# First two weight units in halves between four parts of x, in two open banks; later mem gains; gate sigmoids moved

## The chip, the cores and the metric

The program runs on all 8 cores of one Trainium2 chip. Each core takes 256 of the 2048 rows of the sequence, with 32 rows ahead of them that its convolutions reach back to, so every core does the same work on its own rows and reads all weights. The metric is the device time of the slowest core in microseconds, as a median over runs.

## What is computed

A decoder layer on `x` (1 x 2048 x 1024), all in float32. What matters here is its first part:

```
h = rms_norm(x, mix_pre_norm)
z = h @ w_in                       # 1024 -> 2176, 17 chunks of 128 columns
zp, za, zg, zb, zc, zx = split(z)
ya = pool_mixer(zp, maps, scale)
yb = conformer_conv(za, zg, ...)   # za * sigmoid(zg), 31 taps, layer norm, silu
yc = short_gated_conv(zb, zc, zx)  # zb * conv3(zc * zx)
x = x + rms_norm(concat(ya, yb, yc) @ w_out, mix_post_norm)
```

After it come cross-attention into `mem` (256 tokens, normalised and projected by `wk` and `wv`), and a gated feed-forward part with a convolution. The change touches neither.

## The kernel before, in words

**Products.** Each float32 operand is split into a high part (rounded to the format that TensorE multiplies, by ScalarE) and a low part (what is left, by a subtraction), and a product takes three matmuls: high by high, high by low, low by high (`products`, lines 1219 to 1221). Features lie on the partitions. A chunk of 128 output columns needs one weight unit (128 x 1024 values, 512 KB, 8 blocks of 128) and 24 matmuls into one PSUM bank of 512 columns. For the 17 chunks of `w_in`, called in0 to in16 here in the order of `Z_ORDER` (gate 0, conf 0, gate 1, conf 1, gate 2, conf 2, two pool chunks, then c, x, b three times), the moving side is `x` with its gain, up to 288 columns. The row factor of the norm (1/sqrt of the mean square) is applied afterwards, to what is in the bank.

**A weight unit's way.** SyncE's queue loads it into one of 7 raw buffers (`load`, L382); from unit 7 on a load waits until the buffer's unit has been subtracted. ScalarE makes the high part into one of 5 pair buffers (`weights_hi`, L448), once the chunk that used the pair buffer is done; `following(unit)` stands for the high half of the unit three after the one named. GpSimd makes the low part (L415). For units 0 and 1 it does the first half of the columns and VectorE the second (`second_half`, L816).

**The opening.** SyncE asks for unit 0 and the two halves of `x` at once, waits for the first half of `x`, asks for units 1 and 2, waits for the second, and asks for the parameters (`par`, L391), units 3 and 4, `mem`, the maps, unit 5 and so on. ScalarE makes the high halves of unit 0, then of x (8 pieces, L454), of unit 1, then squares x (L484) with unit 2's high half after the third; VectorE makes the low parts of x (L809) and adds up the squares (L829). TensorE does in0, in1, then `sum_x` (column sums of the squares, L1252), in2 and on. There is no work on TensorE ahead of in0.

**ScalarE's loop over in0 to in16** (an order written out by hand). At n = 0: unit 3's high half, the first guess of the root from `sum_x` (L465, L469), unit 4's high half, the table of the sigmoid, unit 5's high half, `mem_square` of mem's first two pieces (L494, each followed by its gain, L496) and the square of the factor (L518). At n = 1 to 6 one more piece of `mem` each. The three gates' sigmoids (L525) stand at the end of n = 1, 4 and 6. At n = 10 come the maps and the first pooled chunk's high half (L454), the latter after VectorE has pooled it.

**GpSimd** adds mem's squares after the low parts of units 4 to 10 (L424; after unit 4's it waits for mem's second square) and makes mem's low parts after those of units 10 to 17 (L434). **VectorE**, from the factor on: gate by factor (L869), conf by factor (L863), the sigmoid's product (L875, which frees the gate's bank), and then the 93 taps of the long convolution (L855), three chunks of 31, dealt out between all that follows: the pool chunks (L887 to L917, with `pooled_lo`, L807), the short convolutions and the k chunks (L976). Its order is fixed too.

**Banks.** Six of the eight banks take the jobs of this stage in turn (banks 6 and 7 are scratch), so in5 takes bank 0, which gate 0 held. A chunk's bank is free when its values have been taken over; for a pool chunk and a b chunk that is VectorE's last subtraction on it (L807).

Of the kernel before, what the change touches and what calls it, by code (L numbers as in the profile page):

```python
# [24 lines left out]
F32 = mybir.dt.float32  # L25
# [12 lines left out]
RAWS = 7  # L38
# [38 lines left out]
NCONST = C_IDENT + P  # L77
LINE = 16
X_GAINS = -(-KD // LINE) * LINE
X_HALF = X_GAINS + KD // 2 * W  # L80
NPARC = -(-(NPAR + NCONST) // LINE) * LINE


# [16 lines left out]
DOWN_JOBS = [(b, i) for b in range(TB) for i in range(len(DOWN_COLS[b]))]  # L100
GROUP = 3
SUM_AT = 4
SUM_X_AT = 2
SUM_ATT_AT = 6
SHARED = 2
SUM_MEM_AT = 15
MEM_ADD_AT, MEM_LO_AT = 3, 10
MEM_HI_AT = 5
GATE_AT, MAPS_AT, POOLED_AT, SCONV_AT = (1, 4, 6), 10, (10, 12), 15
MEAN_AT = 3  # L110
UNITS = [("in", c) for c in Z_ORDER] + [("k", c) for c in range(KD)] + [("v", 0, g) for g in range(KD // VG)] +\
        [("out", c) for c in range(KD)] + [("v", 1, g) for g in range(KD // VG)] + [("q", c) for c in range(KD)] +\
# [53 lines left out]
def build(nc, x, mem, par, maps, post, w_in, wk, wv, wq, wo, w_out, w_up, w_down, out):  # L166
    with ExitStack() as ctx:
# [102 lines left out]
            return parv[:, PAR_AT[name] + c:PAR_AT[name] + c + 1]  # L270


        x_in = [sem(f"x_in{i}") for i in range(2)]
# [92 lines left out]
        @block.sync  # L366
        def _(sp):
            def load(u):
                if u >= RAWS:
                    sp.wait_ge(lo_done, u - RAWS + 1)  # L370
                    if u - RAWS < SHARED:
                        sp.wait_ge(shared_lo, u - RAWS + 1)
                kind, *n = UNITS[u]
                if kind == "v":
                    src = wv[n[0] * (KD // VG) + n[1]]
                elif kind == "up":
                    src = w_up[2 * n[0] + n[1]]
                elif kind == "down":
                    src = w_down[n[0]]
                else:  # L380
                    src = source[kind][n[0]]
                sp.dma_start(raw[:, u % RAWS, :], src).then_inc(raw_in[u % RAWS], 16)  # L382

            load(0)
# [24 lines left out]
        def _(pool):  # L409
            nc.gpsimd.memset(ones[:, :], 1.0).then_inc(ones_set, 1)  # L410
            for u in range(len(UNITS)):

                pool.wait_ge(hi_done, u + 1)
                n = BLOCK // 2 if u < SHARED else BLOCK
                nc.gpsimd.tensor_tensor(pair[:, u % PAIRS, 1, 0:n], raw[:, u % RAWS, 0:n], pair[:, u % PAIRS, 0, 0:n].bitcast(F32),  # L415
                                        ALU.subtract).then_inc(lo_done, 1)
# [23 lines left out]
        def _(sc):  # L440
# [29 lines left out]
                                     bias=constv[:, C_EXP:C_EXP + 1]).then_inc(guess_ready, 1)  # L470


            tables(LN_SET)
            weights_hi(0)
            for k in range(KD):
                if k % (KD // 2) == 0:
                    sc.wait_ge(x_in[k // (KD // 2)], 16)
                hi("x", hs[:, 0, k, :], xs[:, k, :], x_gain[:, k:k + 1])
            weights_hi(1)
            for k in range(KD):  # L480
# [4 lines left out]
                if k == 2:  # L485
                    weights_hi(2)

            def mem_square(k):

# [2 lines left out]
                if k >= 4:  # L492
                    sc.wait_ge(mem_added, max(1, k - 4))
                nc.scalar.activation(squares[:, k % 4, 0:M], mem_raw[:, k, :], ACT.Square).then_inc(mem_squared, 1)  # L494
                sc.wait_ge(mem_squared, k + 1)
                nc.scalar.activation(mem_raw[:, k, :], mem_raw[:, k, :], ACT.Copy, scale=gain("mem_norm", k)).then_inc(mem_gained, 1)  # L496

# [6 lines left out]
                hi("mem", mem_s[:, 0, k, :], mem_raw[:, k, :])  # L504

            for n, c in enumerate(Z_ORDER):
                if n not in (1, 2):
                    following("in", c)
                if n == 0:
                    sc.wait_ge(par_in, 16)  # L510
                    root_guess("sum_x", D, W)
                    following("in", Z_ORDER[1])
                    tables(ACT.Sigmoid)
                    following("in", Z_ORDER[2])
                    mem_square(0)
                    mem_square(1)
                    sc.wait_ge(factor_made, 1)
                    nc.scalar.activation(factor2[:, :], factor[:, :], ACT.Square).then_inc(factor_squared, 1)  # L518
                if 2 <= n + 1 < KD:
                    mem_square(n + 1)  # L520
                if n in GATE_AT:
                    j = GATE_AT.index(n)
                    sc.wait_ge(gate_in, j + 1)
                    gate = bank(("in", Z_GATE + j))[:, 0:W]
                    nc.scalar.activation(gate, gate, ACT.Sigmoid).then_inc(gate_out, 1)  # L525
# [225 lines left out]
        def _(ve):  # L751
# [60 lines left out]
            def second_half(u):  # L812

                ve.wait_ge(hi_done, u + 1)
                half = slice(BLOCK // 2, BLOCK)
                nc.vector.tensor_tensor(pair[:, u, 1, half], raw[:, u, half], pair[:, u, 0, half].bitcast(F32), ALU.subtract)\  # L816
                    .then_inc(shared_lo, 1)


            second_half(0)  # L820
            ve.wait_ge(x_in[0], 16)
            for k in range(KD):
                lo("x", k, hs[:, 1, k, :], xs[:, k, :], hs[:, 0, k, :], x_gain[:, k:k + 1])
            second_half(1)
# [369 lines left out]
        def _(pe):  # L1194
# [14 lines left out]
            def split_ready(*unit):  # L1209
                u = unit_no[unit]  # L1210
                pe.wait_ge(lo_done, u + 1)
                if u < SHARED:
                    pe.wait_ge(shared_lo, u + 1)
# [41 lines left out]

            pe.wait_ge(ones_set, 1)
            z_first = lambda c: Z_FIRST[c]
            for n, c in enumerate(Z_ORDER):
# [4 lines left out]
                project("in", [(c,)], halves(hs), lo_ready["x"] if n == 0 else None, W, first=z_first)  # L1263
# [211 lines left out]
```

## Time and profile before

| what | value |
|---|---|
| median of 3 runs | 420.92 us (420.78 to 421.12) |
| the profiled execution | 419.73 us |
| its span on core 0, the slowest | 417.9 us |
| spans of the 8 cores | 416.0 to 417.9 us |
| granted clock of the cores | 0.995 to 0.997 |
| busy: PE, POOL, ACT, DVE | 94%, 73%, 59%, 52% |
| DMA | 69.16 MB, 165 GB/s on average |

The span is that of the instructions on the slowest core; 1.8 us of the profiled execution lie around it. PE is TensorE, DVE VectorE, ACT ScalarE, POOL GpSimd, and SPq SyncE's queue, which only issues DMAs here. Busy shares are means over the whole span; the change acts on its first tenth.

### The profile page before, as it was taken

To read this page: it belongs to the slowest core of one execution; us is meant where nothing else is said; L and a number is where in the kernel's file an instruction comes from. 1 tells how busy PE (TensorE), PEld (TensorE's weight loads), DVE (VectorE), ACT (ScalarE), POOL (GpSimd) and SP (SyncE) were. 2 spreads that over 40 slices of the span, in tenths; PEclk is the share of its full clock that TensorE was granted. 3 is DMA by queue.
4 is the path that set the end of the run, shared out by engine and by line. 5 is a ranking of instruction groups with operands and counts; after the bars stand their busy time and mean duration, and the time that the engine had idled before them with its cause. 6 is when DMAs were issued, how large, how long until landed. Compare 5 with 4: busy or idle time off the path is not lost.

```text
span 417.9 us, 7598 instructions; the slowest of 8 cores (416.0 to 417.9 us)
## 1 busy us (share of the span) xinstructions
PE 394.9 (94%) x2914; PEld 375.9 (90%) x2914; DVE 217.2 (52%) x553; ACT 247.1 (59%) x433; POOL 303.7 (73%) x144
## 2 busy tenths in 40 slices
PE   0999989989999999999999999999999999999994
PEld 0899989988899899999999899999999999888883
DVE  1539999977521962661148745544555447000007
ACT  4789536444796485571846886655666555533422
POOL 2479999997559299322962998888888884999830
PEclk9999999999999999999999999999999999999998
DMA  6996565776438457411460776555565563676002
GB/s 166 288 328 228 162 186 153 211 224 181 143 101 209 144 143 207 156 52 52 140 211 5 245 206 200 169 189 190 171 196 165 187 190 114 183 221 199 2 0 102
DMA packets 19332, 69.16 MB, mean 165 GB/s; under 512 B 2144, under 2 KB 2656, under 8 KB 19168
## 3 DMA queue, kind: packets, MB, share of 16 engines
q1 hardware_dynamic: 19296, 68.67, 53.8%
q8 instruction: 23, 0.38, 0.4%
q14 instruction: 13, 0.11, 0.1%
HBM read 67.62 MB, written 1.05 MB: 164 GB/s over the span
## 4 chain that ended last, share of the span: by engine, by line
PE 72%; DVE 16%; DMA 5%; ACT 3%; issue 2%; SPq 1%; DVEq 0%
PE bank L1219 23%; PE bank L1220 22%; PE bank L1221 22%; DVE bank L855 6%; DMA raw<-w_in 3%; DMA x_gained<-x 2%; PE bank L1206 1%; ACT pair L448 1%; DVE hs L809 1%; PE bank L1252 1%; PE bank L1338 1%; DVE bank L943 1%; DVE work L1165 1%; DVE ys L1024 1%; DVE bank L899 1%
## 5 line engine op out<-in xcount | busy, mean ns | idle before, releaser
L415 POOL TENSOR_TENSOR pair<-raw,pair 128x1024 fp32r<-128x1024 f32 (+1 forms) x123 | 292.7, 2401 | 94.8 <-ACT pair L448 94.5
L448 ACT ACTIVATE pair<-raw 128x1024 fp32r<-128x1024 f32 x123 | 129.7, 1058 | 101.1 <-PE bank L1221 94.3
L1219 PE MATMUL bank<-hs,pair 128*128 128x258 f32 (+3 forms) x552 | 159.8, 290 | 14.5 <-DVE hs L809 10.5
L1220 PE MATMUL bank<-hs,pair 128*128 128x258 f32 (+3 forms) x552 | 158.3, 287 | 0.0
L1221 PE MATMUL bank<-hs,pair 128*128 128x258 f32 (+3 forms) x552 | 157.6, 286 | 0.0
L1219 PEld LDWEIGHTS bank<-hs,pair 128*128 128x128 f32 x552 | 105.5, 191 | 16.6 <-issue 10.7
L1220 PEld LDWEIGHTS bank<-hs,pair 128*128 128x128 f32 x552 | 105.6, 191 | 0.1
L1221 PEld LDWEIGHTS bank<-hs,pair 128*128 128x128 f32 x552 | 105.6, 191 | 0.0
L1219 PE MATMUL bank<-split,pair 128*128 128x258 f32 (+1 forms) x192 | 54.5, 284 | 1.8 <-DVE split L807 1.8
L1221 PE MATMUL bank<-split,pair 128*128 128x258 f32 (+1 forms) x192 | 54.3, 283 | 0.0
L1220 PE MATMUL bank<-split,pair 128*128 128x258 f32 (+1 forms) x192 | 54.1, 282 | 0.0
L1219 PE MATMUL bank<-pair,split 128*128 128x512 f32 (+1 forms) x142 | 51.5, 363 | 0.3 <-DVE split L807 0.3
L1221 PE MATMUL bank<-pair,split 128*128 128x512 f32 (+1 forms) x142 | 51.1, 360 | 0.0
L1220 PE MATMUL bank<-pair,split 128*128 128x512 f32 (+1 forms) x142 | 51.0, 359 | 0.0
L1130 DVE TENSOR_TENSOR work<-bank,work 128x258 f32<-128x258 f32 x44 | 18.4, 426 | 53.0 <-PE bank L1221 52.2
L855 DVE SCALAR_TENSOR_TENSOR bank<-work,par_const,bank 128x258 f32<-128x258 f32 x84 | 38.4, 483 | 0.1
L1219 PEld LDWEIGHTS bank<-split,pair 128*128 128x128 f32 x192 | 36.2, 189 | 2.4 <-DVE split L807 2.2
L1140 DVE SCALAR_TENSOR_TENSOR bank<-work,par_const,bank 128x256 f32<-128x256 f32 x88 | 36.4, 482 | 0.5 <-ACT bank L686 0.5
L1220 PEld LDWEIGHTS bank<-split,pair 128*128 128x128 f32 x192 | 36.3, 189 | 0.0
L1221 PEld LDWEIGHTS bank<-split,pair 128*128 128x128 f32 x192 | 36.2, 189 | 0.0
L454 ACT ACTIVATE split<-bank 128x256 fp32r<-128x256 f32 (+1 forms) x59 | 22.0, 382 | 20.7 <-DVE bank L917 7.0
L1219 PEld LDWEIGHTS bank<-pair,split 128*128 128x128 f32 x142 | 26.7, 188 | 4.8 <-DVE split L807 0.5
(129 smaller groups left out, 419.7 us busy)
## 6 DMA issues: line engine op xcount, KB each, us to landing
raw<-w_up SPq DMA_DIRECT2D x44, 512.0 KB, 3.8
raw<-w_down SPq DMA_DIRECT2D x22, 512.0 KB, 3.8
raw<-w_in SPq DMA_DIRECT2D x17, 512.0 KB, 8.5
raw<-wk SPq DMA_DIRECT2D x8, 512.0 KB, 3.5
raw<-wv SPq DMA_DIRECT2D x8, 512.0 KB, 3.6
raw<-w_out SPq DMA_DIRECT2D x8, 512.0 KB, 4.4
raw<-wq SPq DMA_DIRECT2D x8, 512.0 KB, 4.1
raw<-wo SPq DMA_DIRECT2D x8, 512.0 KB, 4.3
```

What stands on the lines that cost most here:

```text
L415: nc.gpsimd.tensor_tensor(pair[:, u % PAIRS, 1, 0:n], raw[:, u % RAWS, 0:n], pair[:, u % PAIRS, 0, 0:n].bitcast(F32), ALU.subtract).then_i ...
L448: nc.scalar.activation(pair[:, u % PAIRS, 0, :], raw[:, u % RAWS, :], ACT.Copy).then_inc(hi_done, 1)
L454: nc.scalar.activation(dst, src, ACT.Copy, scale=scale).then_inc(hi_ready[name], 1)
L809: ins = nc.vector.scalar_tensor_tensor(dst, src, scale, high.bitcast(F32), ALU.mult, ALU.subtract)
L855: do(nc.vector.scalar_tensor_tensor(dst, src, w, sums[k % 2], ALU.mult, ALU.add))
L899: do(nc.vector.tensor_tensor(sums[rows, 2 * n - 1:n_all], sums[rows, 2 * n - 1:n_all], copy[rows, n - 1:n_all - n], ALU.add))
L943: do(nc.vector.scalar_tensor_tensor(sums, src, w, sums, ALU.mult, ALU.add))
L1130: nc.vector.tensor_tensor(uf[:, j % 2, e, :], bank(job)[:, 0:TE], factor[:, 0:TE], ALU.mult).then_inc(free(job), 1)
L1140: ins = nc.vector.scalar_tensor_tensor(cv(j)[:, e, :], uf[:, j % 2, e, k:k + T], gain("ffn_conv_w", k * 2 * KF + e * KF + j), cv(j)[:, e, ...
L1219: nc.tensor.matmul(dst, sh, mh, start=first, stop=False)
L1220: nc.tensor.matmul(dst, sh, ml, start=False, stop=False)
L1221: return nc.tensor.matmul(dst, sl, mh, start=False, stop=last)
```

## The change

`x` comes in four parts of two pieces, and units 0 and 1 in two halves of 512 columns (4 blocks) each. SyncE waits for none of them. TensorE opens the banks of in0 and in1 together: in0's first four blocks, in1's first four, in0's last four, in1's last four; in2 comes ahead of `sum_x`. The low parts of the units' first halves are VectorE's; of the second halves POOL does all for unit 0 and half for unit 1; units 2, 3 and 4 are shared half and half between POOL and VectorE. On ScalarE unit 3's high half moves into the squares of x and unit 4's ahead of the root's guess; the sigmoids stand right behind a high half at n = 0, 3 and 5; the gain of mem's piece k moves to n = k + 4. The order of loads behind unit 2 puts unit 5 ahead of `mem`.

```diff
-X_HALF = X_GAINS + KD // 2 * W
+X_PARTS = 4
+X_CUTS = [0] + [X_GAINS + KD * W * i // X_PARTS for i in range(1, X_PARTS + 1)]
...
-SUM_X_AT = 2
+SUM_X_AT = 3
...
-SHARED = 2
+HALF = BLOCK // 2
+POOL_COLS = {0: (HALF, BLOCK), 1: (HALF, BLOCK * 3 // 4), 2: (0, HALF), 3: (0, HALF), 4: (0, HALF)}
+SHARED = [1, 2, 3, 4]
...
-GATE_AT, MAPS_AT, POOLED_AT, SCONV_AT = (1, 4, 6), 10, (10, 12), 15
+MEM_GAIN_AT = 4
+GATE_AT, MAPS_AT, POOLED_AT, SCONV_AT = (0, 3, 5), 10, (10, 12), 15
...
-            load(0)
-            sp.dma_start(x_gained[:, 0:X_HALF], x[:, 0:X_HALF]).then_inc(x_in[0], 16)
-            sp.dma_start(x_gained[:, X_HALF:X_GAINS + KD * W], x[:, X_HALF:X_GAINS + KD * W]).then_inc(x_in[1], 16)
-            sp.wait_ge(x_in[0], 16)
-            load(1)
+            load_half(0, 0)
+            load_x(0)
+            load_x(1)
+            load_half(1, 0)
+            load_half(0, 1)
+            load_x(2)
+            load_x(3)
+            load_half(1, 1)
             load(2)
-            sp.wait_ge(x_in[1], 16)
             sp.dma_start(par_const[:, :], par).then_inc(par_in, 16)
-            for u in range(3, 5):
+            for u in range(3, 6):
                 load(u)
             sp.dma_start(mem_raw, mem).then_inc(mem_in, 16)
             sp.dma_start(maps_raw[:, :], maps).then_inc(maps_in, 16)
-            for u in range(5, len(UNITS)):
+            for u in range(6, len(UNITS)):
...
             tables(LN_SET)
+            half_hi(0, 0)
+            x_hi(0, KD // 2)
+            half_hi(1, 0)
+            half_hi(0, 1)
+            x_hi(KD // 2, KD)
+            half_hi(1, 1)
+            for k in range(KD):
+                if k in (2, 5):
+                    weights_hi(2 + k // 5)
+                x_square(k)
...
             for n, c in enumerate(Z_ORDER):
-                if n not in (1, 2):
+                if n > 2:
                     following("in", c)
                 if n == 0:
+                    following("in", Z_ORDER[1])
                     sc.wait_ge(par_in, 16)
                     root_guess("sum_x", D, W)
-                    following("in", Z_ORDER[1])
                     tables(ACT.Sigmoid)
                     following("in", Z_ORDER[2])
+                if n in GATE_AT:
...
+                if n == 0:
                     mem_square(0)
                     mem_square(1)
                     sc.wait_ge(factor_made, 1)
                     nc.scalar.activation(factor2[:, :], factor[:, :], ACT.Square).then_inc(factor_squared, 1)
                 if 2 <= n + 1 < KD:
                     mem_square(n + 1)
-                if n in GATE_AT:
...
+                if 0 <= n - MEM_GAIN_AT < KD:
+                    mem_gain(n - MEM_GAIN_AT)
                 if n == MAPS_AT:
...
+            weights_lo(0, 0, HALF, half_made, 1, half_lo)
+            x_lo(0, KD // 2)
+            weights_lo(1, 0, HALF, half_made, 2, half_lo)
+            x_lo(KD // 2, KD)
+            shared(1)
             for k in range(1, KD - 1):
+                if k in (2, 5):
+                    shared(2 + k // 5)
                 ve.wait_ge(x_squared, k + 1)
...
+            shared(4)
             rsqrt(factor[:, :], "sum_x", D, W)
...
+            banks = [filled(job, open_bank(job)) for job, _ in first_two]
+            for half in range(2):
+                for u, (job, f) in enumerate(first_two):
+                    if half:
+                        unit = split_ready(*job)
+                    else:
+                        pe.wait_ge(half_lo, u + 1)
...
+                    for k in range(half * KD // 2, (half + 1) * KD // 2):
...
             for n, c in enumerate(Z_ORDER):
+                if n < 2:
+                    continue
                 if n == SUM_X_AT:
                     column_sums("sum_x", [(x_total, x_added, KD - 2), (x_last, x_squared, KD)], W)
```

## Rows read from the trace of the kernel before

**Rows 1.** Waits of PE over the whole span: us in total, times, longest us.

```profile
PE bank L1219 <- DVE split L807: 3.2, 4, 1.4
PE bank L1219 <- POOL pair L415: 2.1, 3, 0.8
```

**Rows 2.** The chain that ended last: start us, us, what.

```profile
25.63 1.06 ACT pair L448
...
86.23 0.39 PE bank L1219
```

**Rows 3.** Spans of the cores, the line of core 1.

```profile
core 1: 416.2 us, clock 0.997
```

**Rows 4.** Timeline of core 1: SPq, ACT and DVE, one line of each.

```profile
9.71 0.33 SPq L391 DMA_DIRECT2D par_const<-par  x1
...
13.39 1.04 ACT L448 ACTIVATE pair<-raw 128x1024 fp32r<-128x1024 f32 x1
...
28.37 0.46 DVE L875 TENSOR_TENSOR work<-work,bank 128x288 f32<-128x288 f32 x1 [5.90 <-ACT bank L525]
```

**Rows 5.** Timeline of DVE on core 0: the sigmoid's product.

```profile
29.97 0.46 DVE L875 TENSOR_TENSOR work<-work,bank 128x288 f32<-128x288 f32 x1 [5.37 <-ACT bank L525]
```

**Rows 6.** Timeline of SPq on core 0: start us, us, queue, line, operation.

```profile
8.50 0.80 SPq L382 DMA_DIRECT2D raw<-w_in  x2
9.99 0.33 SPq L391 DMA_DIRECT2D par_const<-par  x1
```

**Rows 7.** Timeline of ACT; in brackets the idle time before and what ended it.

```profile
16.05 1.06 ACT L448 ACTIVATE pair<-raw 128x1024 fp32r<-128x1024 f32 x1 [0.46 <-DMA raw<-w_in]
...
21.06 0.50 ACT L465 ACTIVATE work<-bank,par_const 128x288 f32<-128x288 f32 x1 [0.84 <-PE bank L1252]
...
23.10 1.28 ACT L457 ACT_TABLE_LOAD   x1
...
27.03 0.51 ACT L496 ACTIVATE ys<-ys,par_const 128x256 f32<-128x256 f32 x1
...
43.74 1.06 ACT L448 ACTIVATE pair<-raw 128x1024 fp32r<-128x1024 f32 x1 [0.77 <-PE bank L1221]
...
46.39 0.39 ACT L454 ACTIVATE split<-bank 128x258 fp32r<-128x258 f32 x1 [1.28 <-DVE bank L917]
```

**Rows 8.** Timeline of PE: first and last matmul of in0, sum_x, in3, in4, in5.

```profile
9.82 0.58 PE L1219 MATMUL bank<-hs,pair 128*128 128x288 f32 x1 [9.82 <-DVE hs L809]
...
15.47 0.30 PE L1221 MATMUL bank<-hs,pair 128*128 128x288 f32 x1
...
19.83 1.14 PE L1252 MATMUL bank<-work,ones 128*128 128x288 f32 x4
...
23.97 0.29 PE L1219 MATMUL bank<-hs,pair 128*128 128x288 f32 x1
...
27.14 0.29 PE L1219 MATMUL bank<-hs,pair 128*128 128x288 f32 x1
...
31.17 0.37 PE L1219 MATMUL bank<-hs,pair 128*128 128x288 f32 x1 [0.69 <-POOL pair L415]
```

**Rows 9.** Timeline of DVE.

```profile
6.55 0.69 DVE L816 TENSOR_TENSOR pair<-raw,pair 128x512 fp32r<-128x512 f32 x1 [6.55 <-ACT pair L448]
...
23.78 0.47 DVE L869 TENSOR_TENSOR bank<-bank,work 128x288 f32<-128x288 f32 x1
...
47.52 0.43 DVE L807 TENSOR_TENSOR split<-bank,split 128x258 fp32r<-128x258 f32 x1
```

**Rows 10.** Timeline of POOL.

```profile
14.71 1.78 POOL L415 TENSOR_TENSOR pair<-raw,pair 128x512 fp32r<-128x512 f32 x1 [6.34 <-ACT pair L448]
...
27.92 0.74 POOL L424 TENSOR_TENSOR work<-work 128x256 f32<-128x256 f32 x1 [2.35 <-ACT work L494]
...
69.83 26.00 POOL L415 TENSOR_TENSOR pair<-raw,pair 128x1024 fp32r<-128x1024 f32 x11
```

**Rows 11.** DMA issues of the first 10 us: KB each, median us to landing.

```profile
par_const<-par SPq DMA_DIRECT2D x1, 232.0 KB, 6.8
```

More of the change, by code:

```diff
@@ L270, in gain @@
             return parv[:, PAR_AT[name] + c:PAR_AT[name] + c + 1]
-        x_in = [sem(f"x_in{i}") for i in range(2)]
+        x_in = [sem(f"x_in{i}") for i in range(X_PARTS)]
+        half_in, half_made, half_lo = [sem(f"half_in{u}") for u in range(2)], sem("half_made"), sem("half_lo")
         par_in, maps_in, mem_in = sem("par_in"), sem("maps_in"), sem("mem_in")
@@ L370, in load @@
                     sp.wait_ge(lo_done, u - RAWS + 1)
-                    if u - RAWS < SHARED:
-                        sp.wait_ge(shared_lo, u - RAWS + 1)
+                    if u - RAWS in SHARED:
+                        sp.wait_ge(shared_lo, SHARED.index(u - RAWS) + 1)
+                    if u - RAWS < 2:
+                        sp.wait_ge(half_lo, u - RAWS + 1)
                 kind, *n = UNITS[u]
@@ L382, in load, with load_half, load_x @@
                 sp.dma_start(raw[:, u % RAWS, :], src).then_inc(raw_in[u % RAWS], 16)
[L384 to L388 removed]
+            def load_half(u, i):
+                cols = slice(i * HALF, (i + 1) * HALF)
+                sp.dma_start(raw[:, u, cols], w_in[UNITS[u][1]][:, cols]).then_inc(raw_in[u] if i else half_in[u], 16)
+            def load_x(i):
+                cols = slice(X_CUTS[i], X_CUTS[i + 1])
+                sp.dma_start(x_gained[:, cols], x[:, cols]).then_inc(x_in[i], 16)
+            load_half(0, 0)
[6 more added lines that the diff above has]
+            load_half(1, 1)
             load(2)
[L390 removed]
             sp.dma_start(par_const[:, :], par).then_inc(par_in, 16)
[L392 removed]
+            for u in range(3, 6):
                 load(u)
@@ L413, in _ @@
                 pool.wait_ge(hi_done, u + 1)
-                n = BLOCK // 2 if u < SHARED else BLOCK
-                nc.gpsimd.tensor_tensor(pair[:, u % PAIRS, 1, 0:n], raw[:, u % RAWS, 0:n], pair[:, u % PAIRS, 0, 0:n].bitcast(F32),
+                cols = slice(*POOL_COLS.get(u, (0, BLOCK)))
+                nc.gpsimd.tensor_tensor(pair[:, u % PAIRS, 1, cols], raw[:, u % RAWS, cols], pair[:, u % PAIRS, 0, cols].bitcast(F32),
                                         ALU.subtract).then_inc(lo_done, 1)
@@ L470, in root_guess, with half_hi, x_hi, x_square @@
                                      bias=constv[:, C_EXP:C_EXP + 1]).then_inc(guess_ready, 1)
[L473 to L480, printed above, removed]
+            def half_hi(u, i):
+                sc.wait_ge(raw_in[u] if i else half_in[u], 16)
+                cols = slice(i * HALF, (i + 1) * HALF)
+                nc.scalar.activation(pair[:, u, 0, cols], raw[:, u, cols], ACT.Copy).then_inc(hi_done if i else half_made, 1)
+            def x_hi(first, last):
+                for k in range(first, last):
+                    if k % (KD // X_PARTS) == 0:
+                        sc.wait_ge(x_in[k // (KD // X_PARTS)], 16)
+                    hi("x", hs[:, 0, k, :], xs[:, k, :], x_gain[:, k:k + 1])
+            def x_square(k):
                 if 3 <= k < KD - 1:
@@ L506, in _ @@
             for n, c in enumerate(Z_ORDER):
-                if n not in (1, 2):
+                if n > 2:
                     following("in", c)
                 if n == 0:
+                    following("in", Z_ORDER[1])
                     sc.wait_ge(par_in, 16)
                     root_guess("sum_x", D, W)
-                    following("in", Z_ORDER[1])
                     tables(ACT.Sigmoid)
                     following("in", Z_ORDER[2])
+                if n in GATE_AT:
+                    j = GATE_AT.index(n)
+                    sc.wait_ge(gate_in, j + 1)
+                    gate = bank(("in", Z_GATE + j))[:, 0:W]
+                    nc.scalar.activation(gate, gate, ACT.Sigmoid).then_inc(gate_out, 1)
+                if n == 0:
                     mem_square(0)
@@ L810, in lo, with weights_lo, shared, x_lo @@
                 ins.then_inc(lo_ready[name], 1)
[L812 to L824, printed above, removed]
+            def weights_lo(u, first, last, made, count, signal):
+                ve.wait_ge(made, count)
+                cols = slice(first, last)
+                nc.vector.tensor_tensor(pair[:, u % PAIRS, 1, cols], raw[:, u % RAWS, cols], pair[:, u % PAIRS, 0, cols].bitcast(F32),
+                                        ALU.subtract).then_inc(signal, 1)
+            def shared(u):
+                first, last = POOL_COLS[u]
+                weights_lo(u, *((HALF, BLOCK) if first == 0 else (last, BLOCK)), hi_done, u + 1, shared_lo)
+            def x_lo(first, last):
+                for k in range(first, last):
+                    ve.wait_ge(x_in[k // (KD // X_PARTS)], 16)
+                    lo("x", k, hs[:, 1, k, :], xs[:, k, :], hs[:, 0, k, :], x_gain[:, k:k + 1])
+            weights_lo(0, 0, HALF, half_made, 1, half_lo)
[3 more added lines that the diff above has]
+            shared(1)
             for k in range(1, KD - 1):
+                if k in (2, 5):
+                    shared(2 + k // 5)
                 ve.wait_ge(x_squared, k + 1)
@@ L1211, in split_ready @@
                 pe.wait_ge(lo_done, u + 1)
-                if u < SHARED:
-                    pe.wait_ge(shared_lo, u + 1)
+                if u in SHARED:
+                    pe.wait_ge(shared_lo, SHARED.index(u) + 1)
                 return pair[:, u % PAIRS, 0, :], pair[:, u % PAIRS, 1, :]
@@ L1257, in _ @@
             z_first = lambda c: Z_FIRST[c]
+            first_two = [(("in", c), z_first(c)) for c in Z_ORDER[:2]]
+            banks = [filled(job, open_bank(job)) for job, _ in first_two]
[5 more added lines that the diff above has]
+                        pe.wait_ge(half_lo, u + 1)
+                        unit = pair[:, u, 0, :], pair[:, u, 1, :]
+                    for k in range(half * KD // 2, (half + 1) * KD // 2):
+                        if u == 0:
+                            pe.wait_ge(lo_ready["x"], k + 1)
+                        ins = products(banks[u][:, 0:W - f], block_of(unit, k), cut(halves(hs), every, k, slice(f, W)), k == 0, k == KD - 1)
+                    if half:
+                        ins.then_inc(job_done, 1)
             for n, c in enumerate(Z_ORDER):
+                if n < 2:
+                    continue
                 if n == SUM_X_AT:
@@ L1262, in _ @@
                     column_sums("sum_mem", [(total[:, 0:M], mem_added, KD - 1)], M)
-                project("in", [(c,)], halves(hs), lo_ready["x"] if n == 0 else None, W, first=z_first)
+                project("in", [(c,)], halves(hs), None, W, first=z_first)
             for c in range(KD):
```

8 lines of the change are left out of this document (2 added, 6 removed).

## The prediction, made before the change ran

> **What bounds the kernel now.** I read the waits of PE first, since PE is busy for 94% of the span. After its first matmul it waits little: VectorE's low parts hold it four times for 3.2 us, POOL's three times for 2.1 us [rows 1]. So the end moves by what the first matmuls and these waits give back. Then the chain of waits, for what stands behind them. It runs from the landing of unit 5 (its high half starts at 25.63) through ScalarE's mem squares and the first gate's sigmoid into VectorE's taps, and joins PE again only at k5, at 86.23, where PE had waited 1.4 us for VectorE [rows 1, 2]. The opening thus matters less as a start of PE than as a start of VectorE and POOL. The cores show it, as their weights land at different times: on core 1 the sigmoid's product (L875) starts at 28.37 instead of 29.97, 1.6 us earlier, and its span is 416.2 instead of 417.9 us, 1.7 us less [rows 3, 4, 5]. What VectorE and POOL gain around 28 us comes out at the end nearly whole.
>
> So the question is how much earlier each of three starts: VectorE's taps (L875), POOL's run from its first mem add, PE's units.
>
> **The loads.** Before, SyncE asks for units 1 and 2 only when the first half of x is in, at 8.50; the second half is in at 9.99, as the next request shows [rows 6]; unit 2 lands at 16.05, where ScalarE had waited for it [rows 7]. By then unit 0, x, units 1 and 2 have come, 2696 KB. After the change the same 2696 KB stand ahead of unit 2's landing, but all requested without a wait, so the queue doesn't run dry around 9 us. How soon is that? On core 1 unit 2's high half started 3.7 us after the end of x (9.71 to 13.39) without waiting for a DMA [rows 4], where core 0 took 6.1. Core 0's 9.99 plus 3.7 is 13.7; I take 14.0, as unbroken demand of all cores may slow each. Bounds: 16.0 (nothing gained) and 13.1 (earlier does not count, see PE below). The eight smaller requests cost SyncE's queue about 0.40 us each (two in 0.80) [rows 6], long ahead of their data.
>
> **TensorE's opening.** The first matmul came 1.3 us after half of x (8.50 to 9.82) [rows 6, 8]. It now needs half of unit 0 and a quarter of x, 552 KB instead of 1096; at the opening's pace these are in at about 5.7, so it comes at 7.0. In1's first blocks need unit 1's first half, 1096 KB, in at 8.5, then a half high part (0.6, estimated from 1.06 for a whole one) and VectorE's half (0.69) [rows 7, 9]: 9.95. Before, in0 took 23 steps from 9.82 to 15.47, 245 ns each, which for 288 columns is 1.2 GHz, while the profile grants the full clock; in3 took 3.17 us for 24 steps, 132 ns each, 2.4 GHz [rows 8]. The rise came after some 5.7 us of matmuls. The 24 matmuls of the first halves are therefore counted at the low level (end 12.8) and the 24 of the second at the high one: in0 and in1 end at 16.0, given their last low parts by 13.6.
>
> That is not what in2 waits for: unit 2 lands at 14.0, its high part ends at 15.06 (1.06), POOL's half takes 1.78 us beside VectorE's half (0.69), as in the row at 14.71 [rows 7, 9, 10], and PE follows 0.15 later, at 17.0. The halving thus buys POOL 0.6 us of a whole 2.4 (26.00 over 11) [rows 10], not half. The Trainium skill (SBUF — State Buffer, on the port pair that DVE and GpSimd share) says that a VectorE instruction with two SBUF inputs and a GpSimd one that reads SBUF block each other for whole instructions; by that POOL's half, some 1.25 alone as an estimate, would take 1.95 and the gain would be 0.2 less. The row has 1.78.
>
> **From in2 to the gate.** In2 ends at 20.2 (3.17), and `sum_x`, now behind it, starts there; before, 19.83 [rows 8]. The sums of x are held back by unit 3's high part among the squares: 744 KB behind unit 2, it lands some 2.7 us later by core 1's pace, its high part ends at 17.8, VectorE's half at 18.7 and two more sums of some 0.5 by 19.8, so they are next in line. ScalarE's guess follows 1.23 after the start of `sum_x` (21.06), the gate's product on VectorE 2.72 after that and 0.47 long [rows 7, 8, 9]: 24.6. Meanwhile ScalarE has the two guesses (to 22.4, unit 4's high part being ahead of them now), the table load (1.28), unit 5's high part (1.06) and then at 24.8 the sigmoid: L875 at 25.3 instead of 29.97, **4.7 us earlier** [rows 5]. ScalarE then squares two pieces of mem without their gains (0.51 each, moved) [rows 7] by 25.9, and POOL adds at 25.95 instead of 27.92, **2.0 earlier** [rows 10]. Mem itself comes behind unit 5 now; the bytes that were in by 25.6 are in by about 23.7, so it doesn't delay this, with 1.4 us to spare. From its add on POOL had no idle time up to the row at 69.83 and its eleven subtracts [rows 10], so all its units come 2.0 earlier, and in5, which waited 0.69 for it at 31.17 [rows 8], starts at 29.2.
>
> **What is late next.** VectorE's 4.7 doesn't last. Its low part of the first pooled chunk (47.52) needs ScalarE's high part (46.39), and this stands behind unit 13's, which waits for in8 on PE (43.74) [rows 7, 9]. In8 comes 2.0 earlier, so this runs from 41.75: high part, the gain that was moved there, maps, pooled chunk end at 43.9. VectorE waits there 1.3 us and is 3.6 ahead of before. At k5 VectorE therefore allows 3.6; PE allows 2.0 and the 1.4 of its wait [rows 1], 3.4 at least, and up to 4.2 with its earlier waits for VectorE, as far as POOL lets it have them. I take 3.6. Beyond k5 PE works as before and VectorE waits for PE.
>
> Short form: the gain is 17.6 less the landing of unit 2. The profiled execution of 419.73 becomes 416.1 (span 414.3). The median lies 1.2 us above that execution; the same 3.6 off 420.92 give 417.3.
>
> Costed at nothing: the two extra activations of the halves (ScalarE waits for DMA there), VectorE's halves of units 2 to 4 (it waits for squares of x), two open banks (six are free), the later sigmoids (VectorE asks for the second at 27.5, ScalarE is there at 27.9, and two taps and conf 1 lie between). Without that cover each would cost its 0.4 to 0.7 us on VectorE's start.
>
> **Rivals.**
> 1. The queue does not gain: memory is as busy as before and unit 2 lands at 16.0. For it: core 0's loads trail core 1's [rows 4, 6], and only part of that is the wait at 8.50. Against: no request waits any more. The gain is 1.6, 419.3.
> 2. ScalarE gets past n = 10 in time, or VectorE makes up for it, and PE's own bound holds at k5: 4.2, 416.7. For it: VectorE's start is 4.7 earlier. Against: the wait for in8 is in the code's order.
> 3. TensorE's clock stays at 1.2 GHz through the second halves, because its opening is broken by waits for parts of x, which in0 was not. In1 ends at 18.7, in2 starts 1.75 later: gain 1.8, 419.1. The unbroken stretch from 9.95 speaks against.
> 4. Slower: the cut transfers don't overlap. If each of the eight pieces costs its 0.40 on top and the pace stays at that of the first half of x (584 KB in 3.0 us, unit 0 having landed at about 5.5, as VectorE's start at 6.55 shows [rows 9]), unit 2 lands at 8.5 + 8.2 + 3.2 = 19.9 and the kernel is 2.3 slower, 423.2; it decides at 17.6. Against: `par` (232 KB, 1.9 KB rows), asked for at 9.99 behind unit 2, landed 6.8 later [rows 6, 11], only 0.7 us after unit 2. The Trainium skill (DMA: Bandwidth & Descriptors, on bandwidth) speaks for this rival: it wants transfers of 1 MiB, and its table rises from 0.95 us at 64 KB to 6.15 at 1 MB, which makes an estimated 2 us of each 256 KB piece and puts unit 2 beyond 20. By the row of `par`, small pieces in a queue overlap.
>
> **How the numbers follow.** Forecast 0.48, rivals in order 0.18, 0.13, 0.07, 0.09, the rest 0.05. A measurement of this kernel tells about 0.2% (0.84 us) from no change. Faster by more than that is 0.83 (forecast and rivals 1 to 3, less 0.03 of rival 1 whose loads come later still), within it 0.08, slower 0.09. The predicted time is the forecast's, 417.3. The range goes from 416.4 (unit 2 at 13.1: 4.5) to 420.0 (rival 1 with 0.7 more lost), which leaves out rival 4 and the rest.
>
> **What would show it.** First matmul near 7.0; unit 2's high half near 14.0; in2 near 17.0, after POOL; `sum_x` near 20.2; L875 near 25.3; POOL's first mem add near 26.0; in5 near 29.2, still after POOL; VectorE waiting over 1 us for ScalarE ahead of its first pooled low part; k5 near 82.6 with little or no wait. It is wrong if unit 2's high half starts after 16, if matmuls of in2 are 240 ns apart, or if PE meets new waits between 30 and 86.

## The result, and the profile after

The changed kernel takes 417.82 us (417.37 to 418.17, 4 runs), the kernel before 421.02 us (420.78 to 421.8, 4 runs): ratio 0.992, interval 0.9908 to 0.9932, 3.2 us less. The profiled execution took 417.77 us, with a span of 416.0 us on core 4, now the slowest; its counterpart of before was at 419.73 and 417.9 us. So the median fell by 3.2 us and the profiled pair by 2.0. Both numbers are needed below. Executions of 430 us and more, in which cores of a die ran at a much lower clock, are left out of every figure here.

PE on core 4 after the change (L1267 was L1219, L1300 was L1252), to be read beside [rows 8]; start, length, and in brackets the idle time before:

```profile
7.35 0.58 PE L1267 MATMUL bank<-hs,pair 128*128 128x288 f32 x1 [7.35 <-DVE hs L845]
...
13.34 0.37 PE L1267 MATMUL bank<-hs,pair 128*128 128x288 f32 x1 [0.38 <-DVE hs L845]
...
15.87 0.40 PE L1267 MATMUL bank<-hs,pair 128*128 128x288 f32 x1 [0.28 <-POOL pair L432]
...
18.66 0.40 PE L1267 MATMUL bank<-hs,pair 128*128 128x288 f32 x1 [0.94 <-POOL pair L432]
...
21.93 1.14 PE L1300 MATMUL bank<-work,ones 128*128 128x288 f32 x4
...
30.82 0.37 PE L1267 MATMUL bank<-hs,pair 128*128 128x288 f32 x1 [1.40 <-POOL pair L432]
...
84.19 0.39 PE L1267 MATMUL bank<-split,pair 128*128 128x256 f32 x1 [0.64 <-DVE split L843]
```

The first matmul comes at 7.35 instead of 9.82. Yet in2 starts at 18.66, after POOL, and `sum_x` at 21.93, where it was at 19.83; in5, at 30.82, is 0.35 earlier than before. The wait for VectorE at k5 (84.19) shrank from 1.4 to 0.64. ACT (L465 was L448, L552 the sigmoid, L471 at 45.03 the first pooled chunk), beside [rows 7]:

```profile
15.68 1.06 ACT L465 ACTIVATE pair<-raw 128x1024 fp32r<-128x1024 f32 x1 [0.29 <-DMA raw<-w_in]
...
25.52 1.06 ACT L465 ACTIVATE pair<-raw 128x1024 fp32r<-128x1024 f32 x1
...
26.49 0.39 ACT L552 ACTIVATE bank<-bank 128x288 f32<-128x288 f32 x1
...
43.36 1.06 ACT L465 ACTIVATE pair<-raw 128x1024 fp32r<-128x1024 f32 x1 [1.10 <-PE bank L1269]
...
45.03 0.36 ACT L471 ACTIVATE split<-bank 128x258 fp32r<-128x258 f32 x1
```

Unit 2's high half waits for the DMA until 15.68; on core 0 of before it was 16.05. Unit 5's is at 25.52, no longer held by a DMA. VectorE (L923 was L875, L843 was L807), beside [rows 5, 9], and POOL (L432 was L415, L441 was L424), beside [rows 10]:

```profile
26.99 0.45 DVE L923 TENSOR_TENSOR work<-work,bank 128x288 f32<-128x288 f32 x1 [0.27 <-ACT bank L552]
...
45.50 0.43 DVE L843 TENSOR_TENSOR split<-bank,split 128x258 fp32r<-128x258 f32 x1 [1.21 <-ACT split L471]
```

```profile
11.37 1.29 POOL L432 TENSOR_TENSOR pair<-raw,pair 128x512 fp32r<-128x512 f32 x1 [10.43 <-ACT pair L493]
...
16.82 1.78 POOL L432 TENSOR_TENSOR pair<-raw,pair 128x512 fp32r<-128x512 f32 x1 [1.01 <-ACT pair L465]
...
27.60 0.74 POOL L441 TENSOR_TENSOR work<-work 128x256 f32<-128x256 f32 x1 [4.54 <-ACT work L525]
...
28.30 2.37 POOL L432 TENSOR_TENSOR pair<-raw,pair 128x1024 fp32r<-128x1024 f32 x1
```

The sigmoid's product starts 3.0 earlier (26.99 for 29.97), the first pooled low part only 2.0 (45.50 for 47.52), after 1.21 of waiting for ScalarE; POOL's first mem add 0.3 earlier, after 4.54 idle. The chain of waits of the whole span (start, length, what) ties these together:

```profile
5.19 10.47 DMA raw<-w_in
...
15.68 1.07 ACT pair L465
...
16.82 1.79 POOL pair L432
...
18.66 0.40 PE bank L1267
...
22.10 0.99 PE bank L1300 x4
...
27.60 0.74 POOL work L441
...
28.34 2.34 POOL pair L432
...
30.82 0.37 PE bank L1267
...
43.36 1.06 ACT pair L465
...
45.50 0.43 DVE split L843
```

Unit 2's landing, its low part on POOL, in2, `sum_x`, ScalarE's mem squares, POOL's add and unit 5, in5, then in8 with unit 13's high half at 43.36, and from there VectorE's taps up to k5.

### The profile page after: what moved, and what is told of

The parts are those of the page before. It is cut to its first block, busy times and chain, and to the rows that moved or that the text cites. A ratio compares the mean times of both kernels' runs of the same rounds, so it can differ in the third digit from the quotient of the medians.

```text
span 416.0 us, 7621 instructions; the slowest of 8 cores (414.7 to 416.0 us)
## 1 busy us (share of the span) xinstructions
PE 395.7 (95%) x2914; PEld 375.6 (90%) x2914; DVE 219.7 (53%) x557; ACT 246.6 (59%) x435; POOL 300.1 (72%) x144
## 4 chain that ended last, share of the span: by engine, by line
PE 76%; DVE 14%; ACT 3%; DMA 3%; issue 2%; POOL 1%; SPq 1%; DVEq 0%; ACTq 0%
PE bank L1267 24%; PE bank L1268 24%; PE bank L1269 24%; DVE bank L903 4%; DMA raw<-w_in 3%; PE bank L1254 1%; PE bank L1300 1%; DVE hs L845 1%; ACT pair L465 1%; POOL pair L432 1%; PE bank L1403 1%; DVE bank L991 1%; DVE work L1213 1%; DVE ys L1072 1%; DVE split L843 1%
## 5 line engine op out<-in xcount | busy, mean ns | idle before, releaser
L432 POOL TENSOR_TENSOR pair<-raw,pair 128x1024 fp32r<-128x1024 f32 (+1 forms) x123 | 289.8, 2379 | 94.2 <-ACT pair L465 81.3
L465 ACT ACTIVATE pair<-raw 128x1024 fp32r<-128x1024 f32 x121 | 127.6, 1058 | 99.0 <-PE bank L1269 98.7
L1267 PE MATMUL bank<-hs,pair 128*128 128x258 f32 (+3 forms) x552 | 160.1, 290 | 12.9 <-DVE hs L845 8.4
L1267 PEld LDWEIGHTS bank<-hs,pair 128*128 128x128 f32 x552 | 105.2, 191 | 16.0 <-issue 10.9
L1267 PE MATMUL bank<-split,pair 128*128 128x258 f32 (+1 forms) x192 | 54.6, 284 | 0.6 <-DVE split L843 0.6
L1267 PE MATMUL bank<-pair,split 128*128 128x512 f32 (+1 forms) x142 | 51.5, 363 | 0.4 <-DVE split L843 0.4
L1267 PEld LDWEIGHTS bank<-split,pair 128*128 128x128 f32 x192 | 36.2, 189 | 1.3 <-DVE split L843 0.8
L843 DVE TENSOR_TENSOR split<-bank,split 128x256 fp32r<-128x256 f32 (+1 forms) x59 | 24.4, 419 | 12.8 <-ACT split L471 11.9
L1267 PEld LDWEIGHTS bank<-pair,split 128*128 128x128 f32 x142 | 26.7, 188 | 4.8 <-DVE split L843 0.5
```

What stands on the lines that cost most here:

```text
L432: nc.gpsimd.tensor_tensor(pair[:, u % PAIRS, 1, cols], raw[:, u % RAWS, cols], pair[:, u % PAIRS, 0, cols].bitcast(F32), ALU.subtract).the ...
L465: nc.scalar.activation(pair[:, u % PAIRS, 0, :], raw[:, u % RAWS, :], ACT.Copy).then_inc(hi_done, 1)
L843: ins = nc.vector.tensor_tensor(dst, src, high.bitcast(F32), ALU.subtract)
L1267: nc.tensor.matmul(dst, sh, mh, start=first, stop=False)
```

## The experiments

Each ran beside the kernel before on one chip; its medians were 420.44 us for the first four, 420.67 for the late part alone, the opening alone, the changed kernel again and the last one, and 420.4 for the other four, so ratios are compared. By its ratio the changed kernel stands near 417.1 us beside the first four.

**Parameters ahead of unit 2.**

```diff
-            load(2)
             sp.dma_start(par_const[:, :], par).then_inc(par_in, 16)
+            load(2)
```

> The parameters (232 KB) are loaded ahead of unit 2 instead of behind it. Theory A (the landing of unit 2 sets the end, one for one): unit 2's high half starts some 0.7 us later on every core (14.3 to 15.7 now), in2, L923 (the sigmoid's product) and the end too: 418.5 us, 0.7 more than the 417.8 of the changed kernel, ratio to the kernel before about 0.994. Rival B (the start of TensorE, at 7.35 on the slowest core, is what gave the time): the first matmul doesn't move, so 417.8 us.

419.35 us, ratio 0.997 (0.9959 to 0.9981): 2 us lost, more than either theory. Unit 2's high half started at 14.90 to 15.92 on the cores, only some 0.3 us later on average. But on the slowest core PE then waited 2.09 us for POOL, and the windows of the profile (the first number after the engines is PEclk) show what followed:

```profile
16.00:18.00 2.00, 0.81 (x7) 0.57 (x5) 0.98 (x2) 1.62 (x3) 0.94 (x1) 1.00 1.05 332
18.00:19.50 1.50, 0.61 (x2) 0.61 (x3) 0.99 (x3) 1.39 (x3) 0.84 (x1) 0.80 1.00 369
19.50:21.00 1.50, 1.50 (x8) 1.50 (x8) 1.36 (x3) 1.50 (x4) 1.42 (x1) 0.50 0.96 326
21.00:23.00 2.00, 2.00 (x12) 2.00 (x12) 0.84 (x2) 0.45 (x1) 1.84 (x2) 0.67 1.04 337
```

The granted clock falls to half and in2 takes 4.8 us (18.89 to 23.70) instead of 3.3. A core's mean clock tells of it: cores that kept theirs have 0.995 or more, those with the fall 0.991 to 0.994. The three such cores here have spans of 417.0 to 417.8 us, the others 415.3 to 416.2. On these others theory A holds: span and start of unit 2's high half lie as far apart as in the changed kernel (the table at the end of this section). So a good part of the median's loss is the fallen clock: five of the six executions have such a core, and the one without took 418.22 us.

**In0 before in1.**

```diff
-            for half in range(2):
-                for u, (job, f) in enumerate(first_two):
+            for u, (job, f) in enumerate(first_two):
+                for half in range(2):
```

> In0 is finished before in1 starts; all else stays. Theory A1 (unit 2 sets the start of in2 and the clock rises during in0 in spite of its waits): in0 ends near 15.2, in1 takes 3.2 us, in2 still starts near 18.7, so 417.8 us, no change, and the two open banks as such are worth nothing. Theory A2 (the break of 3 us in in0, while it waits for the second half of unit 0 and the third part of x, keeps TensorE at 240 ns a matmul): in1 ends at 21.2, in2 starts 2.5 later, 420.3 us.

419.34 us, 0.9974 (0.9962 to 0.9986), near A2. In0 breaks off for 3.23 us until 13.27, and `sum_x` comes at 23.95:

```profile
6.82 0.58 PE L1267 MATMUL bank<-hs,pair 128*128 128x288 f32 x1 [6.82 <-DVE hs L845]
...
13.27 0.58 PE L1267 MATMUL bank<-hs,pair 128*128 128x288 f32 x1 [3.23 <-DVE hs L845]
...
23.95 1.14 PE L1300 MATMUL bank<-work,ones 128*128 128x288 f32 x4
```

The matmuls stay 240 ns apart until 19.17, half-way through in1. On four cores in0 breaks off for 1.8 to 3.2 us, and these have the spans of 417.1 to 418.1 us; the other four, with 0.8 to 1.6, have 414.4 to 415.6. So the two open banks are worth about 2 us to this opening: in1's first blocks are the work that fills in0's wait.

**Sigmoids back.** `GATE_AT = (1, 4, 6)`.

> The three sigmoids stand where they stood before the change (n = 1, 4, 6). Theory A (VectorE's earlier start is lost again at the first pooled chunk, where it waits 1.2 us for ScalarE): the sigmoid's product starts 1.3 to 1.7 later, VectorE's wait at the first pooled low part shrinks to about nothing, POOL's first mem add comes 0.3 earlier, and the time is 417.8 to 418.2 us. Rival B (the sigmoids' place is a main part of the gain): 1.3 to 1.7 later at the end too, 419.1 to 419.5 us.

416.9 us, 0.9922 (0.9908 to 0.9935): theory A. The product starts at 27.26 on the slowest core (unit 2 came at 15.01 there), and the wait at the first pooled low part is down to 0.17:

```profile
27.26 0.46 DVE L923 TENSOR_TENSOR work<-work,bank 128x288 f32<-128x288 f32 x1 [1.22 <-ACT bank L552]
...
44.53 0.43 DVE L843 TENSOR_TENSOR split<-bank,split 128x258 fp32r<-128x258 f32 x1 [0.17 <-ACT split L471]
```

The later place of the sigmoids costs what VectorE would have waited anyway. Set against the start of unit 2 on each core, it even gains 0.3 us (the table below), which the medians can't tell from nothing.

**Mem's adds one unit later.** `MEM_ADD_AT = 4`.

> GpSimd adds mem's squares after the low parts of units 5 to 11 instead of 4 to 10, so that unit 5's low part doesn't stand behind the first add. Theory A (POOL's idle time ahead of its first mem add, 4.5 us, is on the path by way of unit 5's low part, in5, in8 and the pooled chunk): unit 5's low part starts near 26.6 instead of 28.3, in5 starts without a wait near 29.5 instead of 30.8, and the time falls by 1.2 us to 416.6. Rival B (VectorE or TensorE bind elsewhere): 417.8 us.

416.56 us, 0.9907 (0.9892 to 0.9922); the spans are 412.9 to 414.3 us. Unit 5's low part starts at 26.21, PE no longer waits ahead of in5, and VectorE's first pooled low part stands at 43.67 without a wait. The direction and the places are those of theory A; its 1.2 us lies within what the interval allows beside the change's 0.992, as does half of it. The table below settles the size in the traces: 1.3 to 1.4 us at a given start of unit 2.

**The late part alone**, on the kernel before: sigmoids, gains and the order of unit 5 and mem as in the change.

```diff
-GATE_AT, MAPS_AT, POOLED_AT, SCONV_AT = (1, 4, 6), 10, (10, 12), 15
+GATE_AT, MAPS_AT, POOLED_AT, SCONV_AT = (0, 3, 5), 10, (10, 12), 15
...
+                if 0 <= n - 4 < KD:
+                    mem_gain(n - 4)
...
-            for u in range(3, 5):
+            for u in range(3, 6):
                 load(u)
```

> The kernel before with the late part of the change alone: unit 5 loaded ahead of mem, the sigmoids at n = 0, 3 and 5 behind a high half, mem's gains four steps later; the opening as before. Theory A (unit 2 lands hardly earlier after the change, so what counts is the order of work behind sum_x): unit 5's high part near 24.4 instead of 25.6, the sigmoid's product near 26 instead of 30, POOL's first add near 27 instead of 27.9, VectorE held at the first pooled chunk as in the changed kernel, the time 2.0 to 2.4 us under the kernel before, ratio 0.9945. Rival B (the opening gives the time): less than 0.5 us, ratio 0.999 to 1.0.

418.62 us, 0.995 (0.9932 to 0.9969): theory A's size, and on the six cores that kept their clock the product starts at 24.2 to 26.3. The six executions fall into two groups: 417.66, 417.78 and 417.82 us, and 419.42, 419.44 and 419.77 us. In each of the second group two or three cores have a mean clock of 0.991 or 0.992; in the first none is below 0.995. The profiled one is of the second, and its slowest core shows where: ahead of in1, which waited for unit 1.

```profile
17.39 0.40 PE L1224 MATMUL bank<-hs,pair 128*128 128x288 f32 x1 [1.87 <-POOL pair L415]
```

```profile
16.00:18.00 2.00, 0.61 (x4) 0.62 (x5) 1.27 (x4) 2.00 (x5) 1.81 (x2) 1.00 0.86 259
18.00:20.00 2.00, 2.00 (x11) 2.00 (x10) 1.60 (x4) 1.67 (x5) 1.91 (x1) 0.51 1.01 371
20.00:22.00 2.00, 2.00 (x12) 2.00 (x11) 0.00 (x0) 0.56 (x1) 1.37 (x1) 0.63 1.12 346
```

Core 1 ends at 417.6 us. A wait alone doesn't do it: core 7 of the same execution waited longer, kept its clock at 1.00 and ends at 415.8.

```profile
16.94 0.40 PE L1224 MATMUL bank<-hs,pair 128*128 128x288 f32 x1 [2.08 <-POOL pair L415]
```

Its unit 2 starts 0.46 earlier (15.93 for 16.39), so the fall cost core 1 about 1.3 us.

**The opening alone**: the changed kernel with sigmoids, gains and load order put back.

```diff
-GATE_AT, MAPS_AT, POOLED_AT, SCONV_AT = (0, 3, 5), 10, (10, 12), 15
+GATE_AT, MAPS_AT, POOLED_AT, SCONV_AT = (1, 4, 6), 10, (10, 12), 15
...
-            for u in range(3, 6):
+            for u in range(3, 5):
                 load(u)
```

> The changed kernel with the late part undone: sigmoids back at n = 1, 4 and 6 behind the squares, each gain right behind its square, unit 5 loaded behind mem; the opening of the change stays. Theory A: sum_x comes later than before (22 instead of 19.8), unit 5's high part near 25.5, POOL's first add near 28, the sigmoid's product near 30, so the time is that of the kernel before within 0.7 us, ratio 0.998 to 1.001. Rival B: the opening gives 2 us or more, ratio 0.995 or less.

419.46 us, 0.9971 (0.9961 to 0.998), 1.2 us less than before: between the theories. The trace goes as A says (product at 29.69, first mem add at 27.64), and its span, 417.7, is that of the profiled execution of before, 417.9. The 1.2 us appear only against the median of before. TensorE's clock explains little of them. Of 55 executions of before that ran beside the experiments, 32 have a core whose mean clock is 0.994 or less, and their median is 420.51 us; the 23 without one have 420.34. What differs is how far the cores lie apart: on this chip the slowest core's span has a median of 418.7 us before, with 417.5 as the mean of all cores, and 417.7 with 416.9 for the opening alone. In the trace of before ScalarE waits for the load of unit 5 on every core (0.15 to 1.91 us), and each core's span is 392.2 to 392.4 us more than the time at which that unit's high half starts (23.74 to 25.63). In the opening alone no core waits for this load. That its scatter makes the slow cores of before is likely; the executions without a trace don't show it.

**The changed kernel again.**

> The changed kernel as it is, beside the others on one chip. Every theory expects the ratio of before, 0.992, and the order of events of its first profile: unit 2's high half between 14.3 and 15.7 on the cores, the sigmoid's product between 25.6 and 27.0, VectorE's wait of 1.2 us at the first pooled chunk.

417.63 us, 0.9923 (0.991 to 0.9936). The order of events is the same, with VectorE's wait at 1.2 us on every core; unit 2's high half starts between 13.90 and 15.12, up to 0.4 earlier than expected. On core 0 the opening was broken by a wait for VectorE:

```profile
11.13 0.61 PE L1267 MATMUL bank<-hs,pair 128*128 128x288 f32 x1 [0.91 <-DVE pair L852]
```

There the matmuls stayed 240 ns apart until 15.85, `sum_x` followed the start of unit 2's high half by 7.05 us instead of 6.25, and the core's end came some 0.7 us late.

**A fill ahead of in1, on the late part alone.** `FILL` gets `("in", Z_ORDER[1]): 16`.

> The late part alone on the old opening, as before, and 16 matmuls on constants ahead of in1, some 0.9 us at the high clock, while TensorE waits for unit 1. Theory A (what the new opening adds to the late part is that TensorE no longer waits 1.9 us there, after which its clock falls to half on single cores): no core's mean clock falls below 0.995, all executions lie at the better ones of the late part alone (417.7 to 417.8), ratio to the kernel before 0.992 to 0.993, as the whole change. Rival B (the opening gives 1.2 us by starting in2 and the gate earlier): the fill changes nothing or costs up to 0.9, ratio 0.995 to 0.997.

420.11 us, 0.9991 (0.9983 to 1.0). No core's clock fell in eleven executions, as theory A has it, but its time was missed: the 16 products on float32 constants ran as 32 matmuls and took 3.73 us, not 0.9, which delayed in1. Of the 23 executions of before on the same chip 11 have such a core. That keeping TensorE busy keeps its clock is shown; that a well-sized fill would bring the late part to 417.7 was not tried.

**A fill ahead of in0, on the changed kernel.** `FILL` gets `("in", Z_ORDER[0]): 48`.

> The changed kernel with 48 matmuls on constants ahead of in0 (5.1 us at the low clock, done before x comes), so that the clock is up at the first real matmul. Theory A (in2 waits for unit 2 whatever happens before): the first halves take half the time, TensorE waits longer after them, in2 starts where it did, 417.6 us; more, up to 419.5, where the longer wait ahead of in2 takes the clock down. Rival B (the opening at 1.2 GHz costs): the 24 matmuls at 240 ns cost 2.6 us, 415.0 us.

420.17 us, 0.9998 (0.9989 to 1.0007). Mis-sized in the same way: 96 matmuls until 14.7.

```profile
1.00 13.68 PE L1254 MATMUL bank<-ones 128*128 128x128 f32 x96 [1.00 <-POOL ones L427]
...
24.03 1.14 PE L1300 MATMUL bank<-work,ones 128*128 128x288 f32 x4
```

It says nothing of a short fill, but something else: the first real matmul came 7 us later (14.43) and `sum_x` only 2.1, the end some 3 by the ratios. So about 5 us of a later start are made up ahead of in2, in part because all 48 matmuls of in0 and in1 then ran 132 ns apart.

**Low parts of units 2 to 4 on POOL alone.** `SHARED = [1]`, `POOL_COLS` for units 0 and 1 only.

> The changed kernel, with the low parts of units 2, 3 and 4 made by POOL alone (2.4 us each). Theory A (POOL's half of unit 2, 1.78 us beside VectorE's, is on the path to in2): in2 starts 0.6 later, the end 0.6 later, 418.2 us, ratio 0.9935; up to 2 us more where TensorE's wait of then 1.5 us takes its clock down. Rival B (the two engines hold each other up so far that sharing gives nothing): 417.6 us, ratio 0.992.

418.21 us, 0.9958 (0.9942 to 0.9974). The size is A's upper end, and made of two: three executions at 417.5 to 417.9 us without a fallen clock, three at 418.5 to 419.8 with one. In the trace, where no clock fell, the cost at a given start of unit 2 is 0.4 to 0.7 us, A's 0.6.

**Unit 5 behind mem.**

> The changed kernel with unit 5 loaded behind mem and the maps, as before the change. Theory A (unit 5 then lands near 25, just where its high part is wanted at 25.0 to 25.5): 0 to 0.4 us more, ratio 0.992 to 0.993. Rival B (the order of these loads is what lets the sigmoid run early): unit 5 is waited for by 1 us or more, ratio 0.9945.

417.49 us, 0.9933 (0.9921 to 0.9945), theory A: on the slowest core unit 5's high half starts at 25.13, without waiting for its load.

**Unit 5's high half ahead of the root's guess, with mem's adds later.**

```diff
-MEM_ADD_AT, MEM_LO_AT = 3, 10
+MEM_ADD_AT, MEM_LO_AT = 4, 10
...
                     following("in", Z_ORDER[1])
+                    following("in", Z_ORDER[2])
                     sc.wait_ge(par_in, 16)
                     root_guess("sum_x", D, W)
                     tables(ACT.Sigmoid)
-                    following("in", Z_ORDER[2])
```

> The changed kernel with mem's squares added after units 5 to 11, and in addition unit 5's high part ahead of the root's guess, in ScalarE's idle time of 2 us. If VectorE's start bounds the kernel once POOL is free (theory A), the sigmoid's product comes 1.06 earlier, near 25.5, and TensorE loses its last wait at k5, 0.3 us; what is left are TensorE's waits for POOL at in11 and in12, 1.3 us. The time is 0.3 to 0.6 us less than with the adds moved alone, ratio to the kernel before 0.9885 to 0.9895. Rival B (TensorE alone bounds it then): the same as with the adds moved, 0.990.

416.03 us, 0.9883 (0.9868 to 0.9897), the best version here, 4.6 us under the kernel before and clear of the change's interval. Against the adds moved alone nothing is shown: the intervals overlap, and by the table they lie some 0.1 us apart, near rival B. The product came at 26.25, not 25.5, since the sigmoid then waits 0.88 us for the gate's values; PE still waits 0.40 for VectorE at k5 and 0.60 and 0.64 for POOL at in11 and in12.

**Each core's span, less the start of unit 2's high half on it.** In the runs of this table, other than the kernel before, whose end follows the load of unit 5, this is nearly one figure for all cores that kept their clock. So it tells what the code costs apart from when the loads land.

| run | clock kept, us | clock fallen, us |
|---|---|---|
| kernel before | 401.4 to 403.1 | |
| opening alone | 402.2 to 402.3 | |
| late part alone | 399.7 to 399.9 | 401.2 to 401.3 |
| changed kernel | 400.3 to 400.5 | |
| changed kernel again (without core 0, 401.2) | 400.4 to 400.5 | |
| parameters ahead | 400.4 to 400.6 | 401.8 to 402.0 |
| sigmoids back | 400.0 to 400.3 | |
| unit 5 behind mem | 400.3 to 400.6 | |
| low parts on POOL alone | 400.8 to 401.1 | |
| adds later | 398.9 to 399.1 | |
| unit 5 first, adds later | 398.8 to 399.2 | |

The opening alone and the sigmoids back differ only in the gains of mem and in the order of unit 5 and mem. That order is worth nothing here (unit 5 behind mem), so the later gains bring some 2.2 us. With them ScalarE reaches unit 6's high half 12.7 us after unit 2's and not 14.9 (first line the opening alone, core 3, unit 2 at 15.51; second the sigmoids back, core 0, unit 2 at 15.01).

```profile
30.37 1.04 ACT L465 ACTIVATE pair<-raw 128x1024 fp32r<-128x1024 f32 x1
```

```profile
27.71 1.05 ACT L465 ACTIVATE pair<-raw 128x1024 fp32r<-128x1024 f32 x1
```

## Why the prediction was right, and where it was not

The forecast was 417.3 us, 3.6 less; the median fell by 3.2, inside the range. That the two lie so close is in part luck: the landing of unit 2 missed by 1.7 us, the profiled pair moved by only 2.0, and the rest of the median's fall has a source that the forecast didn't have. Its steps:

*Loads: missed.* Unit 2 was to land at 14.0; its high half starts between 14.29 and 15.68 on the cores, at 15.68 on the slowest. I took the dry queue of core 0 for lost time. But the cores that had been quick are now later: core 3's high half of unit 2 starts at 15.26 after 13.16, core 1's at 14.29 after 13.39. Averaged over the eight cores it is 15.06 after 14.62. What one core left unused others had taken; that they share the memory is the likely cause, and no run here takes the cores apart. This is rival 1, priced at 1.6 us, and the profiled pair moved nearly as it says. Against the measured landing the short form holds, and on every core: 17.6 off the 417.9 of before puts a core's span 400.3 us above the start of unit 2's high half, and the eight cores have 400.3 to 400.5.

*The path behind unit 2: right.* POOL's half took 1.78 us, in2 followed 0.06 after, `sum_x` 3.3 later; product, mem add and in5 are each 1.6 to 1.7 later than forecast, as unit 2 was. The wait of VectorE for ScalarE at the first pooled chunk was forecast at 1.3 us and is 1.21; the experiment with the sigmoids put back shows that it swallowed their earlier place. The prediction has the gains only as terms in ScalarE's order; the table above makes them the part that gives the time. On sharing the port, POOL's 512 columns took 1.29 us alone (11.37) and 1.78 beside VectorE's (16.82). Of VectorE's 0.69 us POOL thus loses 0.49. By the rule of the Trainium skill (SBUF — State Buffer, shared port pair), where the later one waits for the whole instruction, it would lose an estimated 0.64, as it started 0.05 later (16.82 after 16.77); the trace has less.

*What the prediction left out:* the rest of the median's 3.2 us. It took the 1.2 us between the profiled execution of before and the median as fixed. But that execution, at 419.73 us, was quicker than all 55 beside the experiments (419.75 to 422.45, median 420.45), and the change shrinks that distance: its profiled execution is at its median. The late part alone gives 2.1 us, and 2.9 in executions without a fallen clock; the opening alone gives 1.2, and in the profiled pair 0.2. So the order of work behind `sum_x` brings most of the time. The opening costs some 0.6 us at a given start of unit 2 (400.4 against 399.8 for the late part alone), and gives it back in two ways: the cores lie closer together, and with the late part no clock falls, in none of eight executions of the changed kernel, where the late part alone has falls in three of six. The prediction saw the clock as a risk of the new opening only. How the 1.2 us divide between loads that scatter less and anything else stays open.

*Rivals.* The fourth asked for transfers that don't overlap and unit 2 near 20; by the estimate from the table of the Trainium skill (DMA: Bandwidth & Descriptors, Bandwidth) the pieces would put it beyond 20. It came at 15.68, so the cut pieces did overlap. The third, a broken opening that keeps the clock low, didn't happen in the first trace of the change; it did on core 0 of the second, at 0.7 us, and does on four cores when in0 is broken for 1.8 to 3.2 us.

## What to carry to other kernels

A queue that runs dry on one core may be no gain if the other cores already use the bandwidth: look at the same landing on all of them. When several engines run full behind a start, follow each to where it next waits for another; the later start of the sigmoids cost nothing because such a wait was there. And where the slowest of many cores counts, take the start of the work that you think binds from each core's span: one figure on all cores shows that it does bind, and parts what the code costs from when its loads land. A single profile may be an unusually quick execution, so set it beside the spans and mean clocks of the others.

## What the runs showed of the hardware

TensorE's granted clock fell to 0.5 for some 3 us after a wait of 1.87 us on one core (late part alone) and of 2.09 us on another (parameters ahead), with its matmuls at 2.4 GHz before; the chunk behind the wait then took 4.8 us instead of 3.3, and the core's end came 1.3 to 1.6 us later. The length of the wait doesn't decide it: core 7 in the first run (2.08 us) and core 5 in the second (2.49 us) kept their clocks. The granted clock reads 1.00 through the opening, although the matmuls there are 240 ns apart. Products of float32 constants (128 columns) show as two matmuls each: 16 of them took 3.73 us at the high clock, 0.23 each.
